# A decoder step's norms and pooling mixer: square sums and the widest window on GpSimd, and the new pool state turned later

## The chip, the cores and the metric

The kernel runs on one core of a Trainium2 chip. The metric is the device time of one execution in microseconds. A core has TensorE (PE in the profile; its weight loads are PEld), VectorE (DVE), ScalarE (ACT), GpSimd (POOL), SyncE (SP, which issues most transfers here), and 16 DMA engines. SBUF is the working memory and PSUM, in eight banks, takes TensorE's products.

## The reference

256 prompt tokens and 8 sample tokens, 264 columns in all, go through two layers of width 1024. Layer 0 is a pair of convolution mixers and a dense SwiGLU; layer 1 is a pooling mixer and eight experts of which each token takes two. Every part begins with a norm that is scaled and shifted by a conditioning vector. What the change touches, cut:

```python
def rmsnorm(x, g):
    y = xf * lax.rsqrt(jnp.mean(xf * xf, axis=-1, keepdims=True) + EPS)
    return y * g
...
h = rmsnorm(x, p['norm_mix'][i]) * (1 + sc_m) + sh_m
...
for gi, win in enumerate(POOL_WINDOWS):
    s = cs[:, off:off + t, sl] - cs[:, off - win:off - win + t, sl]
    cnt = jnp.minimum(pos + 1, win)
    groups.append(s / cnt - hf[..., sl])
diff = jnp.stack(groups, axis=2)
y = jnp.einsum('ntgc,gcd->ntgd', diff, w_pool)
return y * scale, upad[:, upad.shape[1] - POOL_CTX:]
```

The windows are 2, 4, 8 and 16 tokens, for 256 channels (two tiles) each, and the new state is the last 15 inputs. For the first tokens of the prompt the count is smaller than the window, so their sums have a divisor of their own. A sample token has its past in a state of 15 inputs.

## The kernel before

All is f32 and lies with channels in the partitions: `xT` and `hT` are eight tiles of 128 channels x 264 tokens. There are five programs, one an engine, each with its order written out; they meet at semaphores.

**The order.** `schedule()` (from L76) lists TensorE's steps: the conditioning products `ada` (a layer's six parts come in three super-blocks of eight units, each unit four products of 512 columns), `in`, `out`, `gate`, `up` and `down` products, small turns, and the norm sums. The weight stream follows the same list, one unit of 1 MB a ring slot, 14 slots; SyncE refills a slot once TensorE has counted `ring_used` past it. `bank_uses()` fixes which PSUM bank each result takes.

**A norm** (numbered 0 to 3; the text calls them first to fourth). A residual in `block_residual` (L929, its operations are L934, L935 and L938) updates a tile of `xT` on VectorE. ScalarE squares the tile (`squares`, L667) into `sq`. TensorE multiplies the squares with a matrix of ones and so adds over all channels (`squares_sum`, L1316, products L1321): eight products of 264 columns a norm. In the norms 1 and 2 the products for early tiles stand between the last products of `out` and `down` (`out_sums`, `down_sums`). ScalarE takes the root as a logarithm (L672) and an exponential (L674), VectorE scales (`scaled`, L918), ScalarE shifts (`shifts`, L679), and GpSimd does the eight sample columns (`sample_mod`, L591 to L594). Four `ada` units lie between the sum of norm 1 and the first `gate` products, eight between the sum of norm 2 and the pool stage.

**The pooling mixer.** VectorE makes the window sums by doubling: a window of two for all eight tiles (L1066, L1067), of four for six, of eight for four, of sixteen for two (L1069), and after each one the difference for its own two tiles from the first full token on (L1073). GpSimd does the first tokens (`pool_heads`: L606 multiplies by their shares, L608 subtracts) and the samples (L600, L601). TensorE first turns the new state (`new_c`, L1475), then multiplies the differences (L1490) in four pairs of tiles; a pair waits for `diff_ready` and `heads_ready`. Then come the eight products of norm 3, the router (L1502), and the table of which expert takes which token, after which the expert loop starts. ScalarE copies the new state out of PSUM (L781).

## Time and profile before

| | us |
|---|---|
| runs before | 1343.73, 1347.28, 1347.76 |
| median | 1347.28 |
| profiled execution, first to last instruction (its span) | 1342.1 |
| TensorE busy | 1285.0 |
| VectorE busy | 214.8 |
| ScalarE busy | 125.5 |
| GpSimd busy | 19.3 |

The page gives of the profiled execution its span, from the first to the last instruction; what lies around it is in the time of a run and not on the page. Times in the views are microseconds from the start of the span. The chain of waits follows the work that ended last back from the end, at each step to what released it. The timeline lists instructions by start, and merges neighbours of one kind (xN).

### The profile page before, as it was taken

Reading aid. Unit: us, or ns where it says so; the run is one execution under the profiler, and the core shown is the slowest. Engines: PE = TensorE matmul, PEld = TensorE weight load, DVE = VectorE, ACT = ScalarE, POOL = GpSimd, SP = SyncE. Lnnn points to the kernel's source line nnn. Section 1 sums busy time; section 2 is a strip of 40 time slices with the busy share of each in tenths; the row PEclk is TensorE's granted clock in tenths of the full one; section 3 lists DMA queues with packets and bytes.
Section 4 is the critical chain, followed back from the end, with each engine's and each line's share of the span. In section 5 each row is a group of like instructions: output and inputs, shape, how many; then the busy total and the mean of one; then the engine's idle time right before and its main releaser. Section 6 shows DMA issues by size and latency. Waiting matters only on the chain.

```text
span 1342.1 us, 28835 instructions
## 1 busy us (share of the span) xinstructions
PE 1285.0 (96%) x12945; PEld 742.3 (55%) x12946; DVE 214.8 (16%) x592; ACT 125.5 (9%) x249; POOL 19.3 (1%) x107
## 2 busy tenths in 40 slices
PE   7899999999999699999999999999999999999995
PEld 3777788877886444346543434665343555343553
DVE  0298200000004501010010201002010002010002
ACT  2201310000002310000001000001000001000002
POOL 1000000000002000000000000000000000000000
PEclk9999999999999799999999999999999999999998
DMA  9999467656536299999999899999999999999993
GB/s 336 406 403 390 165 247 243 221 167 231 175 126 242 83 408 417 418 420 424 418 404 355 342 383 422 391 375 419 417 418 420 423 418 418 419 418 419 422 420 133
DMA packets 87886, 462.25 MB, mean 344 GB/s; under 512 B 8747, under 2 KB 12119, under 8 KB 52663
## 3 DMA queue, kind: packets, MB, share of 16 engines
q1 hardware_dynamic: 85937, 456.41, 85.3%
q10 hardware_dynamic: 1814, 3.85, 0.8%
q8 instruction: 108, 1.77, 0.5%
q14 instruction: 27, 0.22, 0.0%
HBM read 458.94 MB, written 2.24 MB: 344 GB/s over the span
## 4 chain that ended last, share of the span: by engine, by line
PE 82%; DMA 13%; issue 2%; DVE 1%; ACT 1%; POOL 1%; SPq 0%; ACTq 0%; DVEq 0%; POOLq 0%
PE bank L1610 36%; PE bank L1364 25%; DMA ring<-in_w_exp_down_dram 13%; PE bank L1632 9%; PE bank L1333 3%; PE bank L1558 2%; PE bank L1664 1%; PE bank L1581 1%; PE bank L1321 1%; PE bank L1262 1%; PE bank L1490 1%; DMA pm_rows<-pmT 0%; PE bank L1502 0%; SPq L502 0%; DVE xT L923 0%
## 5 line engine op out<-in xcount | busy, mean ns | idle before, releaser
L1610 PE MATMUL bank<-ring,HT 128*32 128x512 f32 (+1 forms) x5376 | 510.3, 539 | 3.7 <-DMA ring<-in_w_exp_up_dram 3.4
L1610 PEld LDWEIGHTS bank<-ring,HT 128*32 128x32 f32 x5376 | 180.4, 110 | 321.7 <-issue 308.9
L1364 PE MATMUL bank<-HT,ring 128*128 128x264 f32 x1024 | 232.9, 389 | 2.5 <-POOL HT L594 2.5
L1364 PEld LDWEIGHTS bank<-HT,ring 128*128 128x128 f32 x1024 | 194.6, 191 | 44.0 <-issue 11.1
L1632 PE MATMUL bank<-ring,hid_t 128*32 128x256 f32 x2560 | 149.0, 379 | 2.7 <-DMA ring<-in_w_exp_down_dram 2.7
L1632 PEld LDWEIGHTS bank<-ring,hid_t 128*32 128x32 f32 x2560 | 85.5, 110 | 57.3 <-issue 5.2
L1364 PE MATMUL bank<-BIG,ring 128*128 128x264 f32 x480 | 108.0, 386 | 0.0
L1364 PEld LDWEIGHTS bank<-BIG,ring 128*128 128x128 f32 x480 | 91.1, 190 | 15.5
L1632 PE MATMUL bank<-ring,COND 128*32 128x256 f32 x1568 | 89.3, 380 | 8.5 <-DMA ring<-in_w_exp_down_dram 8.3
L1632 PEld LDWEIGHTS bank<-ring,COND 128*32 128x32 f32 x1568 | 50.0, 110 | 46.3 <-DMA ring<-in_w_exp_down_dram 16.1
L1199 DVE TENSOR_TENSOR hid_t<-bank,hid_t 128x512 f32<-128x512 f32 (+1 forms) x22 | 14.2, 643 | 360.1 <-PE bank L1610 359.6
L1333 PE MATMUL bank<-ring,COND 128*32 128x512 f32 x384 | 49.2, 644 | 2.1 <-ACT COND L648 1.7
L998 DVE SCALAR_TENSOR_TENSOR MIX<-MIX,COND 128x256 f32<-128x256 f32 x120 | 47.8, 475 | 0.0
L1632 PE MATMUL bank<-ring,MIX 128*32 128x256 f32 x576 | 40.4, 379 | 0.0
L820 ACT ACTIVATE hid_t<-bank 128x512 f32<-128x512 f32 (+1 forms) x22 | 12.3, 559 | 293.0 <-PE bank L1610 292.5
L1040 DVE TENSOR_TENSOR BIG<-bank,BIG 128x264 f32<-128x264 f32 x22 | 9.5, 433 | 161.8 <-PE bank L1364 161.8
L825 ACT ACTIVATE MIX<-bank 128x512 f32<-128x512 f32 (+1 forms) x5 | 2.7, 553 | 344.7 <-PE bank L1632 344.7
L1558 PE MATMUL bank<-MIX,ROWS 128*128 128x160 f32 (+1 forms) x64 | 16.2, 338 | 11.9 <-DVE tmp L924 6.5
L1206 DVE COPY MIX<-bank 128x256 f32<-128x256 f32 (+1 forms) x4 | 2.0, 491 | 159.6 <-PE bank L1632 159.6
L1632 PEld LDWEIGHTS bank<-ring,MIX 128*32 128x32 f32 x576 | 19.7, 110 | 11.4
L923 DVE SCALAR_TENSOR_TENSOR xT<-bank,COND,xT 128x256 f32<-128x256 f32 x32 | 15.0, 476 | 67.4 <-PE bank L1664 67.4
L1333 PEld LDWEIGHTS bank<-ring,COND 128*32 128x32 f32 x384 | 10.9, 113 | 26.0 <-issue 21.6
(224 smaller groups left out, 528.7 us busy)
## 6 DMA issues: line engine op xcount, KB each, us to landing
ring<-in_w_exp_gate_dram SPq DMA_DIRECT2D x64, 1024.0 KB, 14.6
ring<-in_w_exp_up_dram SPq DMA_DIRECT2D x64, 1024.0 KB, 15.7
ring<-in_w_exp_down_dram SPq DMA_DIRECT2D x64, 1024.0 KB, 23.6
ring<-in_w_ada_dram SPq DMA_DIRECT2D x48, 1024.0 KB, 12.5
ring<-in_w_exp_gate_dram SPq DMA_DIRECT2D x64, 768.0 KB, 15.6
ring<-in_w_exp_up_dram SPq DMA_DIRECT2D x64, 768.0 KB, 14.1
ring<-in_w_exp_down_dram SPq DMA_DIRECT2D x32, 1536.0 KB, 25.0
ring<-in_w_in_dram SPq DMA_DIRECT2D x10, 1024.0 KB, 25.5
```

Source lines behind the costliest of these rows:

```text
L923: v.scalar_tensor_tensor(xT[:, d, 0:NP], src[:, 0:NP], g[:, d, 0:1], xT[:, d, 0:NP], ALU.mult, ALU.add)
L998: ins = v.scalar_tensor_tensor(yb[:, t, 0:NP], src, v_conv_b[:, t, k:k + 1], yb[:, t, 0:NP], ALU.mult, ALU.add)
L1199: v.tensor_tensor(here, bank[GATE_BANKS[role][g]][:, 0:cols], here, ALU.mult).then_inc(on(f"{role}_hid"), step_of(g, n, most))
L1262: return t_.transpose(out, in_, ident[0:rows, 0:rows])
L1321: ins = t_.matmul(b[:, 0:NT], ones[:], sq[:, d, :], start=(d == 0), stop=(d == DT - 1))
L1333: ins = t_.matmul(b[32 * j:32 * j + 32, :], csT[:, k, :], w[:, j, :], start=(k == 0), stop=(k == DT - 1), skip_group_check=True)
L1364: ins = t_.matmul(banks_of[label][:, 0:NT], w[:, k, f * P:(f + 1) * P], src(k0 + k), start=(k0 + k == 0), stop=(k0 + k == k_tiles - 1))
L1490: ins = t_.matmul(b[:, 0:NT], w[:, 2 * g + k, (d % 2) * P:(d % 2 + 1) * P], diff[:, 2 * g + k, :], start=(k == 0), stop=(k == 1))
L1558: ins = t_.matmul(bank[b][:, i * BOTH + lo:i * BOTH + hi], h_rows[:, t, d * P:(d + 1) * P], pick[t][:, lo:hi], start=(i == 0 and t == 0), ...
L1581: ins = t_.transpose(b[:, i * P:(i + 1) * P], hidT[role, half][g][:, i::tiles], ident[:])
L1610: ins = t_.matmul(bank[GATE_BANKS[role][g]][i * GRP:(i + 1) * GRP, 0:cols], xg[:, k, c0:c0 + GRP], w[:, i, :], start=(k == 0), stop=(k == ...
L1632: ins = t_.matmul(b[i * GRP:(i + 1) * GRP, (g % 2) * DQ:(g % 2 + 1) * DQ], hidT[role, half][g][:, c0:c0 + GRP], w[:, jj, i * DQ:(i + 1) * DQ],
```

## The change

1. In the norms 1, 2 and 3 GpSimd adds the eight tiles of squares into the first (`add_squares`), tile by tile as ScalarE makes them, and TensorE multiplies only that sum with the ones, one product in place of eight. Norm 0 stays.
2. In the schedule the norm's product is a step of its own: behind two `ada` units after `out`, and behind two after `down`. Two `ada` units move from behind the state turns `new_ab` to ahead of the first `gate`, their loads with them.
3. GpSimd makes all four sums of the last two tiles, whose window is sixteen (`pool_widest`). VectorE makes the others.
4. VectorE corrects the sums of the first tokens in place (`head`), and then takes one difference over all tokens; GpSimd keeps the samples (`pool_samples`).
5. The turns of the new pool state go behind the pool products. ScalarE copies the prompt's rows and VectorE the samples'.

```diff
-    steps += late[:4] + [("gate", 0), ("up", 0), ("new_ab",)] + late[4:6] + [("gate", 1), ("up", 1)] + late[6:8]
+    steps += late[:2] + [("ssq", 1)] + late[2:6] + [("gate", 0), ("up", 0), ("new_ab",), ("gate", 1), ("up", 1)] + late[6:8]
...
-    steps += [("state_c",), ("down", 0), ("down", 1)] + ada_steps(1, 2)
+    late = ada_steps(1, 2)
+    steps += [("state_c",), ("down", 0), ("down", 1)] + late[:2] + [("ssq", 2)] + late[2:]
...
+        def window(eng, i, d0, d1):
+            w, dst, src = WINDOWS[i], bufs[i % 2], bufs[(i + 1) % 2]
+            if i == 0:
+                eng.tensor_copy(dst[:, d0:d1, 16:17], hT[:, d0:d1, 0:1])
+                return eng.tensor_tensor(dst[:, d0:d1, 17:], hT[:, d0:d1, 1:NP], hT[:, d0:d1, 0:NP - 1], ALU.add)
+            back = 16 - w // 2
+            return eng.tensor_tensor(dst[:, d0:d1, 16:], src[:, d0:d1, 16:], src[:, d0:d1, back:back + NP], ALU.add)
+        def head(i):
+            w, here = WINDOWS[i], slice(2 * i, 2 * i + 2)
+            first = bufs[i % 2][:, here, 16:16 + w - 1]
+            return nc.vector.scalar_tensor_tensor(first, first, float(w), share[:, 0:w - 1].unsqueeze(1).to_broadcast([P, 2, w - 1]),
+                                          ALU.mult, ALU.mult)
...
+            def add_squares(n):
+                for d in range(1, DT):
+                    pool.wait_ge(on("sq_ready"), n * DT + d + 1)
+                    ins = g.tensor_tensor(sq[:, 0, :], sq[:, 0, :], sq[:, d, :], ALU.add)
+                    if d < DT - 1:
+                        link(ins)
+                ins.then_inc(on("squares_added"), 1)
...
+            def pool_widest():
+                last = len(WINDOWS) - 1
+                pool.wait_ge(on("margins_ready"), 1)
+                pool.wait_ge(on("h_ready"), 3 * DT)
+                for i in range(last):
+                    link(window(g, i, 2 * last, DT))
+                window(g, last, 2 * last, DT).then_inc(on("widest_summed"), 1)
...
-            windowed(0, window(0, 0, 2))
-            difference(0)
-            link(window(0, 2, DT))
-            windowed(1, window(1, 2, DT))
-            difference(1)
-            windowed(2, window(2, 4, DT))
-            difference(2)
-            windowed(3, window(3, 6, DT))
-            difference(3)
+            link(window(v, 0, 0, 2))
+            narrower(0)
+            link(window(v, 0, 2, widest))
+            link(window(v, 1, 2, widest))
+            narrower(1)
+            link(window(v, 2, 4, widest))
+            narrower(2)
+            dve.wait_ge(on("widest_summed"), 1)
+            narrower(3)
...
+            def squares_sum(n):
+                b = claim(f"ssq{n}")
+                if n:
+                    pe.wait_ge(on("squares_added"), n)
+                    ins = t_.matmul(b[:, 0:NT], ones[:], sq[:, 0, :], start=True, stop=True)
...
-            new_c("prompt", NP - CTX, CTX)
-            new_c("sample", NP, NS)
+            pe.wait_ge(on("ends_ready"), 1)
             w = unit()
...
-                    pe.wait_ge(on("heads_ready"), g + 1)
...
-            squares_sum(3, 0, DT)
+            new_c("prompt", NP - CTX, CTX)
+            new_c("sample", NP, NS)
+            squares_sum(3)
```

`narrower(i)` is `head(i)`, a wait for it, and `difference(i)`.

The order of instructions moves at two places. The first is TensorE between the last `out` unit and `gate` (L1364 are the unit's products, L1321 those of the norm, L1333 those of `ada`; in the changed kernel L1389, L1345 and L1358). Before:

```order
L1364 MATMUL bank<-BIG,ring 128x264 [waits ring9_loaded]
L1364 MATMUL bank<-BIG,ring 128x264 x7
L1321 MATMUL bank<-ROWS,COND 128x264 [waits sq_ready,bank3_emptied]
L1321 MATMUL bank<-ROWS,COND 128x264 [waits sq_ready]
L1364 MATMUL bank<-BIG,ring 128x264 x4
L1321 MATMUL bank<-ROWS,COND 128x264 [waits sq_ready] x2
L1364 MATMUL bank<-BIG,ring 128x264 x4
L1321 MATMUL bank<-ROWS,COND 128x264 [waits sq_ready] x4
L1333 MATMUL bank<-ring,COND 32x512 [waits ring10_loaded,bank7_emptied]
```

With the change:

```order
L1389 MATMUL bank<-BIG,ring 128x264 [waits ring9_loaded]
L1389 MATMUL bank<-BIG,ring 128x264 x15
L1358 MATMUL bank<-ring,COND 32x512 [waits ring10_loaded,bank7_emptied]
L1358 MATMUL bank<-ring,COND 32x512 x3
L1358 MATMUL bank<-ring,COND 32x512 [waits ring11_loaded]
L1358 MATMUL bank<-ring,COND 32x512 x3
L1345 MATMUL bank<-ROWS,COND 128x264 [waits squares_added,bank3_emptied]
L1358 MATMUL bank<-ring,COND 32x512 [waits ring12_loaded]
L1358 MATMUL bank<-ring,COND 32x512 x3
```

The unit's 16 products now stand together, and the one product of the norm, which waits for GpSimd (`squares_added`), stands behind two `ada` units; four more follow it.

The second place is the window sums. VectorE before (names as in the text above):

```order
L1066 COPY BIG<-HT 128x2 [waits h_ready]
L1067 TENSOR_TENSOR BIG<-HT 128x2x255
L1073 SCALAR_TENSOR_TENSOR MIX<-BIG,HT 128x2x255 [waits windowed]
L1066 COPY BIG<-HT 128x6
L1067 TENSOR_TENSOR BIG<-HT 128x6x255
L1069 TENSOR_TENSOR BIG<-BIG 128x6x256 [waits dve_chain]
L1073 SCALAR_TENSOR_TENSOR MIX<-BIG,HT 128x2x253 [waits windowed]
L1069 TENSOR_TENSOR BIG<-BIG 128x4x256
L1073 SCALAR_TENSOR_TENSOR MIX<-BIG,HT 128x2x249 [waits windowed]
L1069 TENSOR_TENSOR BIG<-BIG 128x2x256
L1073 SCALAR_TENSOR_TENSOR MIX<-BIG,HT 128x2x241 [waits windowed]
L934 TENSOR_TENSOR tmp<-bank,COND 128x8 [waits bank0_filled]
```

VectorE with the change (L418, L419 and L421 are the sums, L427 the correction of the first tokens, L433 the difference):

```order
L427 SCALAR_TENSOR_TENSOR BIG<-BIG,share 128x2 [waits dve_chain]
L433 SCALAR_TENSOR_TENSOR MIX<-BIG,HT 128x2x256 [waits dve_chain]
L418 COPY BIG<-HT 128x4
L419 TENSOR_TENSOR BIG<-HT 128x4x255
L421 TENSOR_TENSOR BIG<-BIG 128x4x256 [waits dve_chain]
L427 SCALAR_TENSOR_TENSOR BIG<-BIG,share 128x2x3 [waits dve_chain]
L433 SCALAR_TENSOR_TENSOR MIX<-BIG,HT 128x2x256 [waits dve_chain]
L421 TENSOR_TENSOR BIG<-BIG 128x2x256
L427 SCALAR_TENSOR_TENSOR BIG<-BIG,share 128x2x7 [waits dve_chain]
L433 SCALAR_TENSOR_TENSOR MIX<-BIG,HT 128x2x256 [waits dve_chain]
L427 SCALAR_TENSOR_TENSOR BIG<-BIG,share 128x2x15 [waits widest_summed]
L433 SCALAR_TENSOR_TENSOR MIX<-BIG,HT 128x2x256 [waits dve_chain]
```

The sums go over fewer tiles, each difference has a small operation ahead of it, and the last pair of rows waits for GpSimd (`widest_summed`). GpSimd at the same place, before:

```order
L600 TENSOR_TENSOR MIX<-HT,own_share 128x8x8 [waits hs_ready]
L601 TENSOR_TENSOR MIX<-MIX,COND 128x8x8 [waits pool_chain]
L606 TENSOR_TENSOR MIX<-BIG,share 128x2 [waits windowed]
L608 TENSOR_TENSOR MIX<-MIX,HT 128x2 [waits pool_chain]
L606 TENSOR_TENSOR MIX<-BIG,share 128x2x3 [waits windowed]
L608 TENSOR_TENSOR MIX<-MIX,HT 128x2x3 [waits pool_chain]
L606 TENSOR_TENSOR MIX<-BIG,share 128x2x7 [waits windowed]
L608 TENSOR_TENSOR MIX<-MIX,HT 128x2x7 [waits pool_chain]
L606 TENSOR_TENSOR MIX<-BIG,share 128x2x15 [waits windowed]
L608 TENSOR_TENSOR MIX<-MIX,HT 128x2x15 [waits pool_chain]
L591 TENSOR_TENSOR HT<-xT,COND 128x8x8 [waits bank3_filled,bank4_filled,bank7_filled,bank5_filled,x_ready,gain_ready]
```

and with the change (L634 and L635 are the samples, L625 the squares of norm 3, L616 its sample columns):

```order
L634 TENSOR_TENSOR MIX<-HT,own_share 128x8x8 [waits hs_ready]
L635 TENSOR_TENSOR MIX<-MIX,COND 128x8x8 [waits pool_chain]
L418 COPY BIG<-HT 128x2 [waits h_ready,margins_ready]
L419 TENSOR_TENSOR BIG<-HT 128x2x255
L421 TENSOR_TENSOR BIG<-BIG 128x2x256 [waits pool_chain] x3
L625 TENSOR_TENSOR ROWS<-ROWS 128x264 [waits sq_ready]
L625 TENSOR_TENSOR ROWS<-ROWS 128x264 [waits sq_ready,pool_chain] x6
L616 TENSOR_TENSOR HT<-xT,COND 128x8x8 [waits bank3_filled,bank4_filled,bank7_filled,bank5_filled,x_ready,gain_ready]
```

Eight small operations that followed VectorE's sums one by one give way to a copy and four sums that wait for nothing of VectorE's but the cleared margins, and seven sums of squares stand ahead of the sample columns.

## Rows read from the trace of the kernel before

**Rows 1.** The page, 1: busy us (share of the span) x instructions.
```profile
PE 1285.0 (96%) x12945; PEld 742.3 (55%) x12946; DVE 214.8 (16%) x592; ACT 125.5 (9%) x249; POOL 19.3 (1%) x107
```

**Rows 2.** Chain of waits in order of time, 161 to 196 us: start us, us, what.
```profile
161.44 1.89 PE bank L1321 x8
163.33 3.57 PE bank L1333 x32
166.90 28.68 PE bank L1364 x128
```

**Rows 3.** Timeline around the second norm: start us, us, engine line operation [idle before].
```profile
162.14 0.42 ACT L667 ACTIVATE ROWS<-xT 128x264 f32<-128x264 f32 x1 [2.25 <-DVE xT L938]
...
165.08 0.37 POOL L594 TENSOR_TENSOR HT<-HT,COND 128x64 f32<-128x64 f32 x1
```

**Rows 4.** Timeline around the third norm and the window sums' two ends.
```profile
420.64 0.42 ACT L667 ACTIVATE ROWS<-xT 128x264 f32<-128x264 f32 x1 [1.36 <-DVE xT L938]
...
421.87 0.48 ACT L672 ACTIVATE COND<-bank,eps 128x264 f32<-128x264 f32 x1 [0.80 <-PE bank L1321]
...
426.91 0.17 DVE L1066 COPY BIG<-HT 128x2 f32<-128x2 f32 x1 [0.59 <-ACT HT L679]
...
435.73 0.16 DVE L934 TENSOR_TENSOR tmp<-bank,COND 128x8 f32<-128x8 f32 x1
```

**Rows 5.** Chain of waits, the state turns and the fourth norm.
```profile
430.29 1.75 PE bank L1475 x16
...
439.52 3.57 PE bank L1321 x16
443.12 0.49 ACT COND L672
```

**Rows 6.** Timeline, GpSimd's two-input operations, 420 to 437 us.
```profile
420.75 0.31 POOL L591 TENSOR_TENSOR HT<-xT,COND 128x64 f32<-128x64 f32 x1 [255.30 <-DVE xT L938]
...
428.52 1.66 POOL L608 TENSOR_TENSOR MIX<-MIX,HT 128x2 f32<-128x2 f32 x1
...
435.99 0.25 POOL L608 TENSOR_TENSOR MIX<-MIX,HT 128x30 f32<-128x30 f32 x1
```

**Rows 7.** Timeline, VectorE in the window sums and the first pool residual.
```profile
426.99 0.68 DVE L1067 TENSOR_TENSOR BIG<-HT 128x510 f32<-128x510 f32 x1
427.70 0.69 DVE L1073 SCALAR_TENSOR_TENSOR MIX<-BIG,HT 128x510 f32<-128x510 f32 x1
...
428.38 1.75 DVE L1067 TENSOR_TENSOR BIG<-HT 128x1530 f32<-128x1530 f32 x1
...
432.56 1.22 DVE L1069 TENSOR_TENSOR BIG<-BIG 128x1024 f32<-128x1024 f32 x1
...
435.80 0.47 DVE L935 SCALAR_TENSOR_TENSOR xT<-bank,COND,xT 128x256 f32<-128x256 f32 x1
```

**Rows 8.** Timeline, VectorE and GpSimd at the fourth norm (the first row from VectorE alone).
```profile
444.15 0.64 DVE L918 SCALAR_TENSOR_TENSOR HT<-xT,COND 128x256 f32<-128x256 f32 x1 [3.48 <-ACT COND L674]
...
444.15 3.58 DVE L918 SCALAR_TENSOR_TENSOR HT<-xT,COND 128x256 f32<-128x256 f32 x8 [3.48 <-ACT COND L674]
444.19 0.32 POOL L593 TENSOR_TENSOR HT<-HT,COND 128x64 f32<-128x64 f32 x1 [3.13 <-ACT COND L674]
444.59 0.37 POOL L594 TENSOR_TENSOR HT<-HT,COND 128x64 f32<-128x64 f32 x1
...
444.90 0.95 POOL L615 MEMSET ROWS<- 128x1024 f32 x1
```

**Rows 9.** Timeline, pool residuals with their squares, and the router products.
```profile
436.38 0.96 ACT L667 ACTIVATE ROWS<-xT 128x264 f32<-128x264 f32 x2 [2.30 <-DVE xT L938]
...
440.03 0.15 DVE L938 TENSOR_TENSOR xT<-xT,tmp 128x8 f32<-128x8 f32 x1
...
445.48 5.41 PE L1502 MATMUL bank<-HT,router 128*8 128x264 f32 x16 [2.40 <-ACT HT L679]
```

**Rows 10.** Busy time in stretches: PE, PEld, DVE, ACT, POOL, granted clock, DMA, GB/s.
```profile
446.30:449.70 3.40, 3.40 (x10) 1.12 (x9) 1.43 (x4) 1.98 (x5) 0.36 (x1) 0.51 0.00 0
```

More of the change, by code:

```diff
@@ L206, in bank_uses @@
             u += [(f"out{4 * step[1] + t}", OUT0_BANKS[4 * step[1] + t]) for t in range(4)]
-        elif step == ("out", 1, 1):
+        elif step == ("ssq", 1):
             u.append(("ssq1", 3))
@@ L211, in bank_uses @@
             tiles(f"down{4 * step[1] + t}" for t in range(4))
-            if step[1]:
-                tiles(["ssq2"])
+        elif step == ("ssq", 2):
+            tiles(["ssq2"])
         elif step[0] in ("gate", "up"):
@@ L221, in bank_uses @@
             tiles(["state_c0", "state_c1"])
-    u += [("new_c_prompt0", 7), ("new_c_prompt1", 3), ("new_c_sample0", 4), ("new_c_sample1", 5)]
-    u += [(f"pool{d}", d % 6) for d in range(DT)] + [("ssq3", 2)]
+    u += [(f"pool{d}", d % 6) for d in range(DT)]
+    u += [("new_c_prompt0", 7), ("new_c_prompt1", 3), ("new_c_sample0", 4), ("new_c_sample1", 5), ("ssq3", 2)]
     u += [("logits_t", 6), ("logits", 7)] + [(f"rows{t}{h}", 2 * t + h) for t in range(3) for h in range(2)]
@@ L776, in _ @@
             ada_copy(1, 2)
-            def new_c_copies(i, what, rows):
-                for j in range(2):
-                    label = f"new_c_{what}{j}"
-                    empty(label, a.activation(new_c_rows[0:rows, i, j * 512:(j + 1) * 512],
-                                              wait_bank(label)[0:rows, :], ACT.Copy))
-            new_c_copies(0, "prompt", CTX)
-            new_c_copies(1, "sample", NS)
             squares(3)
+            for j in range(2):
+                label = f"new_c_prompt{j}"
+                empty(label, a.activation(new_c_rows[0:CTX, 0, j * 512:(j + 1) * 512], wait_bank(label)[0:CTX, :], ACT.Copy))
             root_mean(3)
@@ L1092, in _ @@
             make_gain(3, v_ffn[:, 1])
+            for j in range(2):
+                label = f"new_c_sample{j}"
+                empty(label, v.tensor_copy(new_c_rows[0:NS, 1, j * 512:(j + 1) * 512], wait_bank(label)[0:NS, :]))
             root_mean(3)
@@ L1314, in column_sums @@
                 fill(label, ins)
-            def squares_sum(n, first, last):
-                b = claim(f"ssq{n}") if first == 0 else bank[plan[f"ssq{n}"][0]]
-                for d in range(first, last):
-                    pe.wait_ge(on("sq_ready"), n * DT + d + 1)
-                    ins = t_.matmul(b[:, 0:NT], ones[:], sq[:, d, :], start=(d == 0), stop=(d == DT - 1))
-                    if n == 3 and d == 0:
-                        ins.then_inc(ring_used, 1)
-                if last == DT:
-                    fill(f"ssq{n}", ins)
+            def squares_sum(n):
+                b = claim(f"ssq{n}")
+                if n:
+                    pe.wait_ge(on("squares_added"), n)
+                    ins = t_.matmul(b[:, 0:NT], ones[:], sq[:, 0, :], start=True, stop=True)
+                else:
+                    pe.wait_ge(on("sq_ready"), DT)
+                    for d in range(DT):
+                        ins = t_.matmul(b[:, 0:NT], ones[:], sq[:, d, :], start=(d == 0), stop=(d == DT - 1))
+                fill(f"ssq{n}", ins)
             def ada(layer, sb, k):
@@ L1349, in _, with gemm_unit @@
             banks_of = {}
-            def gemm_unit(labels, src, k0, k_tiles, ready=None, between=None, k_outer=False):
+            def gemm_unit(labels, src, k0, k_tiles, ready=None, k_outer=False):
                 w = unit()
@@ L1475, in new_c @@
                         ins = t_.transpose(b[0:n, t * P:(t + 1) * P], hT[:, 4 * j + t, c0:c0 + n], ident[:])
+                        if (what, j, t) == ("prompt", 0, 0):
+                            ins.then_inc(ring_used, 1)
                     fill(label, ins)
```

67 lines of the change are left out of this document (23 added, 44 removed).

## The prediction

> **What bounds the kernel now.** I read the page's busy shares first, then the chain of waits in order of time, then the timeline of the stages that the change touches, then the granted clock there. The busy shares [rows 1] say that the kernel is TensorE's: 1285.0 of 1342.1 us, while GpSimd works 19.3 us in all. A share is a mean over stages, so the chain says where TensorE itself is last. Around the second norm (161 to 196 us) it is TensorE without a gap: the last out-projection unit, which has two pieces of the squares' sum in it, a closing piece, four conditioning units in 3.57 us, and at once the gate products behind them [rows 2]. Each f32 product is two instructions there, so the eight products of one norm are 16 instructions in 3.57 us, 0.223 us each [rows 5]; a piece of two products is 0.89 us. Around the third norm and the pool mixer (416 to 445 us) the chain is still written as TensorE's, but behind the eight conditioning units it passes through ScalarE's copy, a turn and the turns of the new state [rows 5] to the pool products, and those wait for VectorE: the window sums begin at 426.91, when the last shifted tile is there, and the first pool residual begins at 435.73 [rows 4], with no gap. Behind it every stage hangs on the one before: squares, their sum, root, scale, router, table. Nothing runs beside that but TensorE, so a microsecond there is one of the whole. The experts start from the table, and their weight transfers are released by it, so I take what is gained or lost before as shifting all behind it as one block.
>
> **The second norm** (norm 1). The change takes 14 of 16 instructions off TensorE, 14 x 0.223 = 3.12 us. It adds seven sums on GpSimd, each 128x264 of two SBUF inputs. No such sum is in the trace. A two-input sum took 0.31 us for 64 elements and 0.25 us for 30 [rows 6]: 1.8 ns an element, so 0.67 us for 264 and 1.13 us for 512. The bounds: below, a one-input write of 1024 took 0.95 us [rows 8], 0.25 us for 264 at no fixed part; above, 0.31 us per 64 in proportion, 4.9 ns an element, gives 1.29 us for 264. I take 0.67, since two rows of the same operation give it; a sum linked to the next by a semaphore then comes every 0.75 us (0.08 us lie between two linked sums, 444.19 + 0.32 to 444.59 [rows 8]). Six of the seven are done while TensorE still multiplies: its tiles come 1.78 us apart. The last square ended at 162.14 + 0.42 = 162.56 [rows 3]; with two 0.89 pieces gone ahead of it, it ends at 160.78, and the sum at 161.50. TensorE ends the unit at 161.44 - 1.78 = 159.66 and two conditioning units (0.89 each) at 161.44, so it waits 0.1 us. Gate then starts at 161.50 + 0.45 + 3.57 = 165.5. What it needs last are GpSimd's samples, ready at 165.08 + 0.37 = 165.45 [rows 3]; they follow the root, so they come 1.0 us sooner, and are early. The two conditioning units put ahead here are the two taken from behind the state turn, so their 1.78 us is paid once, as before. Their loads move ahead of the gate weights with them; the ring holds 14 units and TensorE, not DMA, is last through this stage, so I cost that at nothing, and at 2 to 3 us a late unit if that cover is gone. Together **-3.0 us**.
>
> **The third norm** (norm 2). Only the root matters here, for the way to the windows goes over VectorE and ScalarE, not over TensorE's conditioning units, which end about 3 us earlier to no use. The last square ends 1.78 us earlier (420.64 + 0.42 - 1.78 = 419.28 [rows 4]). Its sum takes 0.67 us, and some 0.35 us go because tiles come 0.89 us apart while sum, square and residual share that time: 420.3. From a last square to the root's start 0.81 us pass (421.06 to 421.87 [rows 4]): 421.1, 0.8 us earlier. The windows start at **426.1** for 426.91.
>
> **The windows.** VectorE alone becomes shorter: copy and first sum 0.76, the 1020 sum 1.21 (between 0.68 for 510 and 1.75 for 1530), 1.22 for 1024, 0.68 for 512, four scaled differences at 0.69 [rows 7], and four corrections of a few tokens at some 0.2, in all 7.4 us against 8.8 (426.91 to 435.73). The correction takes GpSimd's two small operations off the end: before, the last of them ended at 436.24 [rows 6]. But GpSimd now sums 4 x 512 elements beside VectorE, and the trace shows that they don't run beside each other. A product of two elements took 1.66 us from 428.52, until VectorE's 1.75 us sum ended, where thirty took 0.25 us beside a VectorE operation that reads a PSUM bank [rows 6, 7]. The other way round, a scale of 256 elements took 0.64 us when GpSimd's product stood at the same place, where eight took 3.58 us [rows 8]. So I take the two as excluding each other while they stream. A 512 sum streams 512 x 1.8 = 0.93 us, of which some 0.1 us falls in what VectorE spends between two operations, so four hold it up by 4 x 0.83 = 3.3 us. Last difference at 426.1 + 7.4 + 3.3 = **436.8**, 1.1 us later than before. Bounds: 0 if they run beside each other; 4 x 1.13 = 4.5 if the whole operation is kept from VectorE.
>
> The Trainium skill (SBUF — State Buffer, "Who interferes with whom") speaks against this part: a VectorE instruction with two SBUF inputs and a GpSimd instruction that reads SBUF share a port pair, and whoever comes second waits for the whole instruction. By that the sum below would be 1.2 us worse; the rows agree on who waits and give the shorter hold.
>
> **The fourth norm** (norm 3). The state turns (1.75 us [rows 5]) go from ahead of the pool products to behind them, and stand where TensorE waits anyway; two state copies go to VectorE and end before the root. Pool residuals took 4.45 us for eight (435.73 to 440.03 + 0.15), and the second square was there 1.61 us after their start (436.38 + 0.96 [rows 9]). Now the second square is at 436.8 + 1.6 = 438.4 and seven sums at 0.75 follow: 443.7. GpSimd is slower than the residuals (0.55 us a tile), so **GpSimd sets the end**, and its sums also hold up the small sample sums of VectorE, which doesn't matter as long as it is ahead. The root starts 0.81 us later, at 444.5. Before, it started at 443.12 [rows 5]: TensorE's eight products (439.52 to 443.09) were last. So the path loses **1.4 us** here, with the gains of the third norm already in it.
>
> The Trainium skill (GPSIMD Engine Reference, "Elementwise — side-by-side cycle accounting") gives 4497 ns for a two-input sum of 2048. By that, as an estimate, a 264 sum would take some 0.75 us and a 512 sum 1.3 us, and the sum below would be 1.5 us worse.
>
> **The clock.** TensorE stood from 443.1 to 445.5 [rows 5, 9], and from 446.3 to 449.7 it was granted 0.51, the 1.2 GHz level [rows 10]. Ten router instructions fill those 3.4 us, and all 16 took 5.41 us [rows 9]; at the upper level one of 264 columns takes 0.223 us, at the lower 0.44, the double. Now it has less to do and longer to wait ahead of the router. If all 16 run at 0.44 they take 7.1 us, 1.7 us more, if none does, 3.6 us, 1.8 us less. I take the upper side, **+1.5 us**, since the wait ahead of them grows.
>
> **The sum.** -3.0 + 1.4 + 1.5 = -0.1 us. It is made against the profiled execution, whose span is 1342.1 us; the page gives no time around it. The median of the runs shown is 1347.28, 5.2 us above that span, and I apply the difference to it: **1347.2 us, no change**. About 0.3%, 4.0 us, can be told from no change.
>
> **The rivals.**
> - *GpSimd paces the norms in earnest (slower).* If a sum costs by the upper bound, 1.29 us, the seven of the fourth norm take 9.6 us rather than 5.25, and the windows lose 4 x (2.5 - 0.93) = 6.3 us more: some +10 us, 1357. It decides from a 264 sum of about 0.9 us on (1.5 us more in the seven, 2.2 in the windows, some in the rest). For it: no row of GpSimd with more than 64 elements and two inputs. Against: 30 and 64 elements differ by 0.06 us [rows 6]. 0.15.
> - *They run beside each other (faster).* The difference is done 3.3 us earlier, the root at 441.2: -3.0 - 1.9 + 0 to 1.5, so 1342.5 to 1344. For it: 64-element products beside VectorE's scale took 0.37 us, little over 0.32 [rows 8]. Against: the 1.66 us. 0.15.
> - *The clock falls already among the pool products.* TensorE now waits between their pairs. The second difference is there at 426.1 + 5.0 + 3.3 = 434.4 (the parts above, with all four holds by then), and three pairs of 3.56 us from there end at 445.1; residual 0.6, square 0.42 and sum 0.67 make 446.8 for 443.7. That is 3.1 us more, 1350.3. For it: the fall at 446.3 came after a wait of 2.4 us, and TensorE would wait some 3 us ahead of the second pair. Against: the first pair is 1.8 us of solid work just before. 0.18.
> - The forecast: 0.52, itself 1344 to 1350.
>
> **The numbers.** Slower by over 0.3% (over 1351.3): nearly all of the first rival and a fifth of the third: 0.19. Faster (under 1343.2): some half of the second, and a little of the forecast, where GpSimd's sum comes near its lower bound: 0.12. The rest 0.69. The range 1342.8 to 1352.0 takes in the forecast, most of the second and the third, and the near end of the first.
>
> **What would show it.** After: one product per norm behind the first on TensorE; the gate products start about 3 us earlier; GpSimd's 264 sums at about 0.67 us and its 512 sums longer than 1.13 where VectorE is busy; VectorE's 1024 sum longer than 1.22; the last difference some 1 us later against the gate's start than before; seven GpSimd sums in a row ahead of the last root. I am wrong if the 512 sums take their own time with VectorE at work beside them, if a 264 sum costs over 0.9 us, if the clock is at half among the pool products, or if the experts don't follow the table's shift.

## The result and the profile after

In six runs each the changed kernel took 1342.0 us (1341.56 to 1343.16) and the kernel before 1346.17 us (1343.73 to 1347.76): a ratio of 0.997, 95% interval 0.9957 to 0.9984, faster by 0.3%. The forecast was 1347.2 us, no change, with 1342.8 as its lower end. Later sets narrow the gap: over all sets before has a median of 1344.7 us (124 runs, 1341.0 to 1349.5) and the changed kernel one of 1342.9 us (31 runs, 1340.5 to 1346.7), 1.8 us or 0.13% less. Of the changed kernel's later sets the second alone gave a ratio of 0.9999 (0.9987 to 1.001), the third 0.9987 (0.9976 to 0.9999). So there are two questions: what the change does in the stages, and why that shows so unevenly.

The profiled execution took 1343.16 us (span 1341.3). The page's busy shares, to be laid beside [rows 1]:

```profile
PE 1277.4 (95%) x12903; PEld 746.0 (56%) x12904; DVE 219.8 (16%) x597; ACT 124.5 (9%) x247; POOL 36.1 (3%) x125
```

TensorE has lost 42 instructions (three times 14) and GpSimd has gained 16.8 us of work. Chain of waits around the second norm, after (start us, us, what), beside [rows 2]:

```profile
162.12 0.75 POOL ROWS L625
162.87 0.14 issue
163.00 0.68 PE bank L1345 x2
163.69 3.57 PE bank L1358 x32
167.26 28.68 PE bank L1389 x128
```

GpSimd's last sum now stands in the chain, with 0.75 us, and one closing product (L1345) in the place of eight. The gate products start no sooner than in [rows 2]: two more conditioning units (1.78 us) now stand ahead of them, and the clock was at half for longer at the start of this execution, see below. Timeline of the pool stage, after (start us, us, engine, line, operation, shapes, idle time before and what ended it), beside [rows 7] and [rows 9]:

```profile
425.50 1.03 POOL L419 TENSOR_TENSOR BIG<-HT 128x510 f32<-128x510 f32 x1
425.53 1.02 DVE L427 SCALAR_TENSOR_TENSOR BIG<-BIG,share 128x2 f32<-128x2 f32 x1
426.61 5.81 POOL L421 TENSOR_TENSOR BIG<-BIG 128x512 f32<-128x512 f32 x3
427.53 2.02 PE L1502 MATMUL bank<-MIX,ring 128*128 128x264 f32 x8 [1.12 <-DVE MIX L433]
429.36 1.95 DVE L421 TENSOR_TENSOR BIG<-BIG 128x1024 f32<-128x1024 f32 x1
433.23 7.29 PE L1502 MATMUL bank<-MIX,ring 128*128 128x264 f32 x24 [3.68 <-DVE MIX L433]
434.84 0.69 DVE L433 SCALAR_TENSOR_TENSOR MIX<-BIG,HT 128x512 f32<-128x512 f32 x1
437.15 5.70 POOL L625 TENSOR_TENSOR ROWS<-ROWS 128x264 f32<-128x264 f32 x7 [4.72 <-ACT ROWS L706]
440.36 1.91 PE L1487 MATMUL bank<-ident,HT 128*15 128x128 f32 x16
440.56 0.17 DVE L968 TENSOR_TENSOR tmp<-bank,COND 128x8 f32<-128x8 f32 x1 [0.16 <-PE bank L1502]
442.99 0.68 PE L1345 MATMUL bank<-ROWS,COND 128*128 128x264 f32 x2 [0.72 <-POOL ROWS L625]
445.85 3.72 PE L1516 MATMUL bank<-HT,router 128*8 128x264 f32 x16 [2.18 <-POOL HT L619]
```

Read it from above. VectorE's correction of two elements (L427) started 0.03 us behind GpSimd's 510 sum and ended 0.02 us behind that sum's end, and its 1024 sum took 1.95 us where [rows 7] has 1.22: the two engines exclude each other. TensorE waits 3.68 us ahead of the second pool pair. GpSimd's seven sums take 5.70 us. And the router's 16 instructions take 3.72 us, where [rows 9] has 5.41. Stretches of the same execution (busy time of PE, PEld, DVE, ACT, POOL, then granted clock, DMA share, GB/s), beside [rows 10]:

```profile
38.20:45.02 6.82, 5.80 (x13) 4.55 (x14) 5.95 (x13) 4.47 (x9) 0.69 (x2) 0.50 1.05 406
434.15:437.56 3.41, 3.41 (x10) 2.59 (x9) 3.38 (x15) 1.22 (x3) 0.41 (x1) 0.50 0.01 5
445.85:449.57 3.72, 3.72 (x17) 1.37 (x18) 2.31 (x6) 2.86 (x7) 1.57 (x4) 1.00 0.00 0
```

The clock is at its lower level (1.2 GHz) at the start and among the pool products, and back at the upper level (2.4 GHz) in the router.

### The profile page after: what moved, and what is told of

It reads as the page before. It is cut to its first block, busy times and chain, and to the rows that moved or that the text cites. A ratio compares the mean times of both kernels' runs of the same rounds, so it can differ in the third digit from the quotient of the medians.

```text
span 1341.3 us, 28791 instructions
## 1 busy us (share of the span) xinstructions
PE 1277.4 (95%) x12903; PEld 746.0 (56%) x12904; DVE 219.8 (16%) x597; ACT 124.5 (9%) x247; POOL 36.1 (3%) x125
## 4 chain that ended last, share of the span: by engine, by line
PE 80%; DMA 13%; DVE 2%; issue 2%; POOL 1%; ACT 1%; SPq 0%; DVEq 0%; ACTq 0%; POOLq 0%
PE bank L1624 36%; PE bank L1389 25%; DMA ring<-in_w_exp_down_dram 13%; PE bank L1646 9%; PE bank L1572 2%; PE bank L1358 2%; PE bank L1678 1%; PE bank L1595 1%; PE bank L1286 1%; POOL ROWS L625 1%; SPq L527 0%; DVE xT L957 0%; ACT MIX L890 0%; PE bank L1516 0%; PE bank L1337 0%
## 5 line engine op out<-in xcount | busy, mean ns | idle before, releaser
L1624 PEld LDWEIGHTS bank<-ring,HT 128*32 128x32 f32 x5376 | 189.1, 110 | 312.5 <-issue 298.2
L1389 PE MATMUL bank<-HT,ring 128*128 128x264 f32 x1024 | 234.0, 390 | 2.5 <-POOL HT L619 2.5
L1389 PEld LDWEIGHTS bank<-HT,ring 128*128 128x128 f32 x1024 | 195.4, 192 | 43.6 <-issue 10.3
L1389 PE MATMUL bank<-BIG,ring 128*128 128x264 f32 x480 | 107.3, 386 | 0.0
L1389 PEld LDWEIGHTS bank<-BIG,ring 128*128 128x128 f32 x480 | 91.1, 190 | 15.5
L1646 PEld LDWEIGHTS bank<-ring,COND 128*32 128x32 f32 x1568 | 50.2, 110 | 47.8 <-DMA ring<-in_w_exp_down_dram 18.5
L1358 PE MATMUL bank<-ring,COND 128*32 128x512 f32 x384 | 49.3, 645 | 1.7 <-ACT COND L687 1.7
L625 POOL TENSOR_TENSOR ROWS<-ROWS 128x264 f32<-128x264 f32 x21 | 15.7, 746 | 371.7 <-ACT ROWS L706 370.9
```

Of the source, the lines that this page charges most:

```text
L625: ins = g.tensor_tensor(sq[:, 0, :], sq[:, 0, :], sq[:, d, :], ALU.add)
L1358: ins = t_.matmul(b[32 * j:32 * j + 32, :], csT[:, k, :], w[:, j, :], start=(k == 0), stop=(k == DT - 1), skip_group_check=True)
L1389: ins = t_.matmul(banks_of[label][:, 0:NT], w[:, k, f * P:(f + 1) * P], src(k0 + k), start=(k0 + k == 0), stop=(k0 + k == k_tiles - 1))
L1624: ins = t_.matmul(bank[GATE_BANKS[role][g]][i * GRP:(i + 1) * GRP, 0:cols], xg[:, k, c0:c0 + GRP], w[:, i, :], start=(k == 0), stop=(k == ...
L1646: ins = t_.matmul(b[i * GRP:(i + 1) * GRP, (g % 2) * DQ:(g % 2 + 1) * DQ], hidT[role, half][g][:, c0:c0 + GRP], w[:, jj, i * DQ:(i + 1) * DQ],
```

## The experiments

All runs are read by the same four points of the timeline: A, the start of the window sums; B, the end of the last difference; C, ScalarE's root of the fourth norm; D, the end of the router's last product. "Start" is how long the granted clock stood at half between 36 and 46 us. "Filled" means that TensorE was given products whose results nobody uses, in place of a wait. The medians stand beside before's in the same set.

| run | start, us | A | B - A | C - B | D - C | median (before) |
|---|---|---|---|---|---|---|
| before | 3.4 | 426.91 | 8.90 | 7.31 | 7.77 | 1346.17 |
| before again | 6.8 | 427.77 | 8.90 | 7.31 | 7.77 | 1345.56 (1344.73) |
| changed | 6.8 | 424.74 | 10.80 | 8.17 | 5.87 | 1342.0 (1346.17) |
| changed again | 6.8 | 424.47 | 10.80 | 8.16 | 5.87 | 1343.03 (1343.95) |
| changed, third | 3.4 | 423.38 | 10.80 | 8.15 | 7.54 | 1342.98 (1344.49) |
| changed, two more | 3.4, 3.4 | 423.55, 423.66 | 10.80 | 8.16 | 7.55, 7.54 | 1341.1, 1344.02 (one run each) |
| norms 2, 3 only | 0 | 421.73 | 8.90 | 7.30 | 7.75 | 1341.68 (1344.73) |
| no GpSimd windows | 3.4 | 423.41 | 9.77 | 8.15 | 8.79 | 1345.54 (1344.73) |
| fourth norm on TensorE | 6.8 | 424.47 | 10.80 | 8.59 | 7.77 | 1344.61 (1344.73) |
| state turns ahead | 6.8 | 424.95 | 10.80 | 8.27 | 8.59 | 1344.94 (1343.95) |
| norms 2, 3, router's wait filled | 6.8 | 424.99 | 8.90 | 7.31 | 6.08 | 1339.46 (1343.95) |
| changed, waits filled | 6.8 | 424.79 | 10.81 | 8.16 | 5.86 | 1342.45 (1344.49) |
| fourth norm shared, filled | 3.4 | 424.50 | 8.90 | 6.37 | 6.09 | 1338.91 (1344.49) |
| no GpSimd windows, filled (2nd) | 6.8 | 424.34 | 9.76 | 8.16 | 5.86 | 1343.72 (1344.67) |

**Before, again** (no edit).

> The kernel before, unchanged, in further executions. The six times of before stand in two groups, 1343.7 to 1345.1 and 1347.3 to 1347.8, the changed kernel's in one, 1341.6 to 1343.2. Theory A (start-up): the groups differ by where the granted clock's half-level stretches lie, in the start (span 38 to 45) and behind the router (446 to 450, 456 to 470); another profile then has the same engine work between those stretches to within 0.2 us, and a span of 1342 or 1346 according to the stretches. Theory B: the groups differ by the experts' transfers; the stages up to 475 then agree within 0.5 us and the difference lies behind. Median forecast 1346.2 again; a median of 1343 or less would say that the measured gain of the change is mostly scatter of before.

Theory A in part. Between the points all differences repeat to 0.01 us, and A moves with the start. But the stretch behind, from the first expert product to the end, also differs: 867.4 us in the first profile (474.78 to 1342.14) and 868.7 in this one (475.40 to 1344.06); over all profiles here it runs from 865.6 to 872.5. So a single execution says nothing on a change of 2 us, and the stages do. (In the version with the shared norm the start itself came 1 us late: its first in-product began at 40.17, not 39.2, hence its A. Some profiles had 3.4 to 10.2 us more at half between 20 and 31 us; the column leaves these out.)

**The second and third norm alone** on GpSimd (against before; the second norm's sum moves in the schedule as in the change).

```diff
             for n in range(4):
+                if n in (1, 2):
+                    add_squares(n)
                 sample_mod(n)
...
-    steps += [("state_c",), ("down", 0), ("down", 1)] + ada_steps(1, 2)
+    late = ada_steps(1, 2)
+    steps += [("state_c",), ("down", 0), ("down", 1)] + late[:2] + [("ssq", 2)] + late[2:]
```

> The kernel before with the second and third norm's squares added by GpSimd, and nothing else: windows, corrections, state turns and the fourth norm stay as before. Theory A (the two traces side by side): the gate products begin 2.7 us sooner, the window sums 3.3 us sooner in all, and everything behind shifts by that with the router still at the half clock: 1346.2 - 3.3 = 1342.9, and the rest of the change is worth 4.2 - 3.3 = 0.9 us. Rival B: these two norms are the whole gain, 1342.0, the rest nets nothing. Rival C: the earlier stages' gain is taken up behind them (transfers of the experts, or a longer half-clock stretch), 1345 or more, and the change's gain is the clock at the router.

A ratio of 0.9978 (0.9969 to 0.9988), 3.05 us: theory A for these two norms, which said 3.3. Its other half, 0.9 us for the rest, did not hold: the changed kernel's later sets gave 0.9 and 1.5 us in all, so the rest nets nothing or costs, as in rival B. Up to the root of the fourth norm it costs: C - A is 16.20 here and 18.97 in the changed kernel, 2.8 us more.

**The windows on VectorE again.**

```diff
                     pool_samples()
-                    pool_widest()
...
-            link(window(v, 1, 2, widest))
+            link(window(v, 1, 2, DT))
```

> The changed kernel with all four pairs' window sums on VectorE again (corrections of the first tokens stay on VectorE, the samples' on GpSimd). Theory A (the two engines exclude each other): VectorE's way without GpSimd beside it is 7.4 + 1.6 = 9.0 us for the 10.8 measured, so the last difference comes 1.8 us sooner against the windows' start; GpSimd's seven sums of the fourth norm follow as before, the root 1.8 us sooner: 1340.2. Rival B: GpSimd's 512 sums pay for themselves (the difference no sooner than 10.8): 1342.0 or more. Rival C: TensorE's wait among the pool products becomes shorter, the clock falls at the router instead, some 1.7 us back: 1341.9, with the root sooner all the same.

Rival C in the stages; its time, 1341.9 us, missed by 3.6. GpSimd's windows cost 10.80 - 9.77 = 1.03 us (theory A said 1.8: VectorE alone takes 9.77, not 9.0), and the root comes that much sooner, but the router is at the half clock for longer. TensorE, timeline of this run:

```profile
429.60 6.21 PE L1489 MATMUL bank<-MIX,ring 128*128 128x264 f32 x24 [2.24 <-DVE MIX L433]
435.64 1.91 PE L1474 MATMUL bank<-ident,HT 128*15 128x128 f32 x16
440.60 0.68 PE L1332 MATMUL bank<-ROWS,COND 128*128 128x264 f32 x2 [3.05 <-POOL ROWS L625]
443.46 6.66 PE L1503 MATMUL bank<-HT,router 128*8 128x264 f32 x16 [2.18 <-POOL HT L619]
```

It is done with the pool products sooner, and waits 3.05 us ahead of the closing product, where it waited 0.72 in the changed kernel. With this start (3.4 us) the changed kernel's router is at half too and takes 5.41 us, so only the step from 5.41 to 6.66 can be laid to the longer wait.

**The fourth norm on TensorE again**, state turns ahead of the pool products.

```diff
-                if n:
+                if n in (1, 2):
                     add_squares(n)
...
+            new_c("prompt", NP - CTX, CTX)
+            new_c("sample", NP, NS)
             w = unit()
```

> The changed kernel with the fourth norm as before: eight products on TensorE, the new state turned ahead of the pool products and copied by ScalarE. Theory A: residuals go at 0.55 us a tile again rather than 0.82, but TensorE is last: 16 instructions of 0.223 behind the pool products, which end at 440.5 with the clock at half among them, so the root comes at 444.2 for 443.7, and the router is at the full clock still: 1342.5. With the router at the half clock 1344.2. Rival B: GpSimd's seven sums at 0.82 were what was last, and without them the root comes by 442.5: 1340.8.

Theory A with the router at the half clock: 0.42 us more to the root (0.5 forecast), 1344.61 us (1344.2). The next run has the turns at the same place and the sum on GpSimd: its root is 0.32 us sooner and its router ends 0.50 us later. So behind GpSimd's windows neither engine is clearly the better place for this sum.

**The state turns ahead**, all else as changed (the closing product in two pieces of columns).

```diff
+            new_c("prompt", NP - CTX, CTX)
+            new_c("sample", NP, NS)
             w = unit()
...
-            new_c("prompt", NP - CTX, CTX)
-            new_c("sample", NP, NS)
             squares_sum(3)
```

> The changed kernel with one thing undone: the new state is turned ahead of the pool products again and copied by ScalarE there; GpSimd still sums the widest pair and the squares of the fourth norm. Theory A (what TensorE does ahead of the router sets its clock): the turns no longer stand between the pool products and the closing product, TensorE waits some 3 us and then 2.2 us more ahead of the router, and the router's 16 instructions take the half clock, 5.4 us and more for 3.7, as in the run with the fourth norm on TensorE and in the one without GpSimd's windows: from root to router's end 7.8 us for 5.9, so 1.9 us more than the changed kernel. Rival B: the router's clock in the changed kernel is an accident of one execution; then this run's differs from it in nothing that repeats, and the medians of both agree within 1 us.

```profile
443.19 0.79 PE L1348 MATMUL bank<-ROWS,COND 128*128 128x256 f32 x4 [2.46 <-POOL ROWS L625]
446.38 6.22 PE L1524 MATMUL bank<-HT,router 128*8 128x264 f32 x16 [2.40 <-ACT HT L718]
```

Theory A (timeline above): with waits of 2.46 and 2.40 us the router takes 6.22 us for 3.72, and the median is 1.9 us over the changed kernel's of the same set.

**The changed kernel again, a third time, and two single executions** (no edit).

> The changed kernel, unchanged, in further executions, beside the same runs of before as the others here. Stage by stage, with half-clock time taken off, everything up to the root repeats within 0.2 us. Theory A: from root to router's end 5.9 us again, median 1342 and 2.7 us under before (whose 35 runs had a median of 1344.7, not 1346.2). Rival B: the clock at the router differs between executions: 7.8 us here, and the median goes to 1343.5. Rival C: the gain of 4 us repeats.

> The changed kernel a third time, for its median beside the same runs of before. Two sets so far give -4.2 us and -0.9 us; the two profiles agree in all stages up to the experts (3.2 us sooner than before, start-up taken off) and the experts' stage alone takes 867.4 to 868.7 us in four profiles of both kernels. Theory A: the effect is that of the stages, -3 us or a little less, and the two medians are its scatter: 1341 to 1342 where before has 1344 to 1345. Rival B: the experts' stage takes the gain back, as its transfers do not start sooner in proportion: within 1 us of before.

> One more profile of the changed kernel. Theory A (where the half-clock stretches lie in the pool stage is set by what went before, at the start): with the fall among the pool products 9.4 us behind the windows' start the router is at the full clock, 5.9 us from root to its end; with 8.0 it is at the half, 7.6 us. Rival B: the two don't go together.

> The same once more, with the same two cases: a fall at 9.4 us goes with 5.9 us from root to router's end, one at 8.0 with 7.6 us. Any other place tells against sorting the executions by it.

The second profile repeats the first. The third and both single ones have the router at the half clock. Stretches of the third run, then its router in the timeline:

```profile
38.84:42.25 3.41, 2.96 (x7) 2.38 (x8) 3.41 (x7) 2.62 (x7) 0.19 (x1) 0.50 1.06 398
431.37:434.78 3.41, 2.90 (x7) 2.29 (x8) 3.31 (x11) 0.02 (x1) 0.00 (x0) 0.50 0.17 70
445.02:448.43 3.41, 3.41 (x10) 1.03 (x8) 1.76 (x5) 2.31 (x6) 1.02 (x4) 0.50 0.00 0
```

```profile
444.47 5.41 PE L1516 MATMUL bank<-HT,router 128*8 128x264 f32 x16 [2.18 <-POOL HT L619]
```

All five profiles sort by the start: 6.8 us of half clock there goes with a fall among the pool products 9.4 us behind A and a router of 3.72 us; 3.4 us goes with a fall at 7.9 to 8.2 us and a router of 5.41 us. The wait ahead of the router is 2.18 us in both cases, so that wait alone does not decide its level. Both theories on the size miss, each from one side: the gains in the sets are 4.2, 0.9 and 1.5 us.

**The second and third norm, and the router's wait filled** with five products into the router's own bank, which the router overwrites.

```diff
+            b = claim("logits_t")
+            for d in range(5):
+                t_.matmul(b[:, 0:NT], ones[:], sq[:, d, :], start=True, stop=True)
             pe.wait_ge(on("hs_ready"), 4)
```

> The second and third norm on GpSimd as in the run with these alone, and five products of 264 columns on TensorE into the router's own bank behind the fourth norm's eight; they are overwritten by the router, so that nothing but the wait of 2.4 us is filled (five take 2.2 us). Theory A: the clock at the router is what TensorE's wait ahead of it costs: root to router's end 5.9 for 7.75 us, 1.8 us less, 1339.9 for 1341.7. Rival B: the clock falls all the same, and nothing changes. Rival C: the fall only moves on to the table or the gather, 1341.7.

```profile
440.99 2.39 PE L1512 MATMUL bank<-ROWS,COND 128*128 128x264 f32 x10
443.56 3.72 PE L1517 MATMUL bank<-HT,router 128*8 128x264 f32 x16 [0.18 <-ACT HT L691]
```

Theory A: the same products in the same place take 3.72 us once the wait ahead of them is filled. The start is no rival here: before's router is at half with 3.4 and with 6.8 us. Ratio 0.997 (0.9958 to 0.9981).

**Also the table's waits filled**, 18 products of 256 columns.

```diff
+            warm_up(b, 6)
             pe.wait_ge(on("pm_ready"), 1)
...
             passes = pe.value_load(flag[0:1, 2 * NE:2 * NE + 1], min_val=1, max_val=2)
+            warm_up(bank[0], 4)
```

> As the run before this one, with products of 256 columns also in TensorE's waits of the table stage (1 ahead of the positions, 6 ahead of the turn, 3 ahead of the flags, 4 ahead of the number of passes, 4 behind it), into banks that are free there. Theory A: the gather's 48 instructions run at the full clock as well: gather to first expert product 6.9 us or less for 9.1, 2.3 us less than the run before this, 1337.6. Rival B: the experts' weights set the end, and what the gather gains is waited for there: 1339.9. Rival C: the products in the way hold up the flags and the table: gather later, 1341 or more.

1339.39 us, as without them: rival B in effect. In the profiled execution, the longest of the five (1342.57 us), the gather runs at the full clock, but the first expert product waits for ScalarE (timeline):

```profile
459.00 0.33 ACTq L851 DMA_DIRECT2D pm_rows<-pmT  x1
465.71 0.83 ACTq L855 DMA_DIRECT2D BIG<-pm_rows  x2
467.62 0.43 PE L1583 MATMUL bank<-COND,ROWS 128*128 128x160 f32 x2
469.11 1.28 ACT L822 ACT_TABLE_LOAD   x1 [18.30 <-issue]
470.99 2.33 PE L1635 MATMUL bank<-ring,HT 128*32 128x512 f32 x12 [2.93 <-ACT HT L822]
```

ScalarE read the table back 6.71 us after it had begun to write it; in the run without these products it was 5.05 us (459.48 to 464.53). There the gather was not last; why the median stays where it was is not shown by it.

**The changed kernel, waits filled**: 7 products ahead of the second pair, 1 and 4 ahead of the closing product and the router.

```diff
+                if d == 2:
+                    warm_up(b, 7)
                 if d % 2 == 0:
                     pe.wait_ge(on("diff_ready"), g + 1)
```

> The changed kernel with TensorE's waits of this stage filled: 7 products of 256 columns in the wait ahead of the second pool pair, 1 ahead of the closing product, 4 ahead of the router, into banks that are free and are overwritten. Theory A: the fall of the clock among the pool products costs 0.2 us at most, as VectorE waits only 0.16 us for TensorE in all residuals (what paces them is GpSimd's sums, 0.81 us each); the root stays 18.8 to 19.0 us after the windows' start, the router takes 3.7 us as before, and the time is the changed kernel's. Rival B: that fall costs up to the 1.7 us by which it lengthens TensorE's products: the root at 17.3 us, 1.7 us less.

```profile
433.29 5.61 PE L1509 MATMUL bank<-MIX,ring 128*128 128x264 f32 x24 [0.77 <-DVE MIX L433]
437.21 5.68 POOL L625 TENSOR_TENSOR ROWS<-ROWS 128x264 f32<-128x264 f32 x7 [4.72 <-ACT ROWS L706]
```

Theory A: the 24 pool instructions take 5.61 us for 7.29, and the root is where it was with the same start. GpSimd's sums set the pace; the half clock among the pool products cost nothing.

**The windows on VectorE, waits filled**, in two forms: six products into the router's bank, then five into the closing product's own.

```diff
+            warm_up(claim("ssq3"), 5)
             squares_sum(3)
+            b = claim("logits_t")
+            warm_up(b, 4)
```

> The changed kernel with the windows on VectorE alone, as in the run without GpSimd's windows, and TensorE's waits ahead of the closing product (6 products of 256 columns) and ahead of the router (4) filled. Theory A: there only the router's clock ate what the windows gave: root 17.9 us after the windows' start for the changed kernel's 19.0, router's 16 instructions 3.7 us for 6.7: 3.0 us under that run and 1.1 under the changed kernel, 1341.6. Rival B: GpSimd's windows are worth their place: no less than the changed kernel, 1342.8 or more.

> The changed kernel with the windows on VectorE alone, TensorE's waits ahead of the closing product (5 products of 256 columns, into the closing product's own bank) and ahead of the router (4) filled. Theory A: root 17.9 us after the windows' start, router's 16 instructions 3.7 us, router's end 23.8 us after the windows' start for the changed kernel's 24.8 (full clock) or 26.5 (half): 1.1 us under the changed kernel with filled waits, 1341.4. Rival B: with the root sooner something else holds the router, 24.8 again and 1342.4.

The first form missed: its bank came free late, the products began at 440.28 and held the closing product up, so that C - B is 9.29 and the median 1342.43 (before 1344.49). The second did what theory A says in the stages (C - A 17.92, D - A 23.78), but its median, 1343.72 on another chip (before 1344.67), doesn't show the 1.0 us, which is less than the scatter.

**The fourth norm shared**: three sums on GpSimd, five products on TensorE, on top of the version with the router's wait filled.

```diff
+                last = DT - 1 if n < 3 else 3
+                for d in range(1, last + 1):
...
+                tiles = (4, 0, 5, 6, 7) if n == 3 else range(first, last)
```

> The version with the second and third norm on GpSimd and the router's wait filled, and the fourth norm shared: GpSimd adds the first four squares (three sums), TensorE takes five products (the fifth tile, the sum, the sixth to the eighth). Theory A: TensorE's 16 instructions (3.57 us) behind the pool products were what was last in that version; with ten (2.23 us) the last square is, some 0.5 us behind them, and the root comes 16.2 - 0.9 = 15.3 us after the windows' start: 1338.6 for 1339.5. Rival B: GpSimd's three sums hold VectorE's residuals up by 0.27 us each, and the last square is 0.8 us later: 1339.5, no gain.

Theory A: the root 15.27 us behind A, as C - B falls from 7.31 to 6.37 and B - A stays. 1338.91 us, ratio 0.996 (0.9945 to 0.9975): it beats both kernels (the changed one took 1342.98 in this set). GpSimd's three sums and TensorE's ten instructions share the time (timeline, then chain):

```profile
435.01 2.39 POOL L616 TENSOR_TENSOR ROWS<-ROWS 128x264 f32<-128x264 f32 x3 [1.18 <-ACT ROWS L680]
```

```profile
437.21 2.54 PE bank L1341 x10
```

## Why the prediction was wrong

Two terms failed: the clock at the router, and the level that the sum was put on. The other steps held within 0.5 us.

- **The second norm, -3.0 us.** Held: with the same start, the down products begin at 336.63, 336.78 and 336.90 for 339.66, 2.9 us sooner. A sum took 0.74 to 0.75 us, not 0.67, and the closing product started 0.14 us behind the last one, so that TensorE waited 0.31 us, not 0.1. The sign given for it, gate products 3 us earlier, did not fit the prediction's own 165.5 for 166.9: two conditioning units moved ahead of them, and they start 0.7 to 1.0 us sooner (165.85 to 166.12 for 166.83).
- **The third norm, -0.8 us.** The root came 3.4 us sooner in these three (418.35 to 418.63 for 421.87), so 0.5 us of its own, with the same larger sums.
- **The windows, 10.7 us.** Measured 10.80, in every profile of the changed kernel, and right in both parts. Four operations of VectorE were held up: beside the same ones in the run without GpSimd's windows they took 0.86, 0.84, 0.73 and 0.94 us longer, 3.4 in all for the 3.3 forecast. That leaves 7.4 us of its own work, as forecast. The Trainium skill (SBUF — State Buffer, "Who interferes with whom") has the second engine wait for the whole instruction of the first; the correction that ends 0.02 us behind GpSimd's sum agrees with it.
- **The fourth norm.** From last difference to root 8.16 us for the 7.7 forecast: the seven sums took 5.70 us for 5.25, since one takes 0.74 to 0.75 us, here as in the other norms. From a figure of the Trainium skill (GPSIMD Engine Reference, "Elementwise — side-by-side cycle accounting"), 4497 ns for a two-input sum of 2048, the prediction had estimated some 0.75 us for one sum; the trace agrees.
- **The clock, +1.5 us. This step failed.** It said that TensorE has less to do and longer to wait ahead of the router, so that all of it runs at half. From root to the router's end it took 5.87 us in two of five profiles and 7.54 in three, for 7.77: -1.9 or -0.2. The turns and the closing product stand in the wait that I had thought longer, and the last wait is 2.18 us for 2.40. Longer waits went with more half clock: with the turns ahead the router took 6.22 us at a start that gave the changed kernel 3.72, and without GpSimd's windows 6.66 for 5.41, in one profile each. With the waits filled it took 3.72 us in every profile, after either start.
- **The sum, -0.1 us.** At the first expert product it is -1.4 with 3.4 us of half clock at the start (474.78 to 473.25, 473.49, 473.43) and -2.6 with 6.8 (475.40 to 472.77 and 472.79). By parts, in the first case: -2.9 - 0.5 + 1.9 (windows) + 0.85 (fourth norm) - 0.2 (router) - 0.5 (gather and table) = -1.4; in the second: -3.2 (A) + 1.9 + 0.9 - 1.9 - 0.3 = -2.6.
- **The level. This step failed too.** I put the sum on 1347.28, the median of three runs, though the profiled execution behind every row was some 3 us shorter (its span and the 1.9 us that lie around the changed kernel's make 1344.0). Before's median over 124 runs is 1344.7: 2.6 of the miss of 5.2 us is this. The change's own 1.3 to 2.5 us more make it 3.9 to 5.1; what is left lies within the scatter of single executions.
- **The uneven gain.** An execution's time goes with its mean granted clock, which each run lists: the lower the clock, the longer the time. Before's executions at 0.985, 0.987 and 0.989 took 1347.4, 1345.2 and 1343.9 us on average (10, 37 and 22 of them), the changed kernel's 1344.4, 1342.6 and 1341.4 (5, 7 and 4). In the second set, which gave 0.9 us, before had its highest mean, 0.9885 (0.9866 to 0.9874 in the other sets that list it). So a part of the unevenness is before's level in each set. This is a correlation: the changed kernel's fall among the pool products lowers its mean at no cost, and the experts' stage varies by more than its half-clock stretches: 872.5 us with the turns ahead and 868.6 in the first profile of the changed kernel, with stretches of the same lengths (3.4, 3.4 and 8.2 to 8.3 us).
- **The rivals.** GpSimd in earnest: no, 0.75 us. Beside each other: no. The fall among the pool products came in every profile of the changed kernel without fillers, and for the price I gave it, 3.1 us, it cost nothing, as the residuals wait 0.16 us for TensorE. I had added it to the path without asking who is last there.

What stays open: the two cases of the router go with the start in five profiles of five, but why the clock falls once or twice at the start, what share of executions has each, and what else varies in the experts' stage, wasn't settled.

## What to carry to other kernels

Compare stage by stage, between points that repeat (here to 0.02 us), before believing a difference of medians that is smaller than the scatter of a single run. A term for the clock needs the waits ahead of the stage after the change, counted one by one on TensorE, with both levels as cases, and a fall cost nothing where TensorE was not last. Moving a sum off TensorE paid where TensorE had other work to go on with, and lost where the next engine was waiting (C - B of 8.15 for 7.31 us with the windows on VectorE); shared between both engines it took least, 6.37. A short wait ahead of the router's products was worth filling.

## What the runs showed of the hardware that was not expected

The granted clock at the start differs between executions of one kernel (3.4 or 6.8 us at half between 36 and 46 us, both in the kernel before and in the changed one), and in the changed kernel's five profiles this goes, 400 us later, with which stage is at half: a slower start is paid back at the router. In the kernel before it isn't: its router took 5.41 us after either start. Products whose results are thrown away are enough to keep the router at the upper level (2.39 us of them took D - C from 7.75 to 6.08 us).
